# Encoder layer on one core: held small loads, split key rows, per-head cross-attention and an early block count

### What is the reference?

```python
h = x
hn = rms_norm(h, norm_mix_g)
q, k, v, u, g_a, g_s = split(hn @ w_in)                  # 1024 x 4096
lam = exp(sum(lambda_q1 * lambda_k1)) - exp(sum(lambda_q2 * lambda_k2)) + 0.2
s = einsum('bqhcd,bkhd->bhcqk', q, k) * 64 ** -0.5       # 4 heads, 2 components c of 64
p = softmax(s); w = p[:, :, 0] - lam * p[:, :, 1]; o_a = rms_norm(w @ v, subln_g) * 0.8
o_s = s5_mixer(u, a_re, a_im, log_dt, b, c, d_skip, w_glu)
h = h + (sigmoid(g_a) * (o_a @ w_branch_attn) + sigmoid(g_s) * (o_s @ w_branch_ssm)) @ w_mix_out

q = rms_norm(h) @ w_xq; k, v = split(rms_norm(mem) @ w_xkv)    # 4 heads of 256, 256 memory tokens
h = h + (softmax(q k^T / 16) @ v) @ w_xo

logits = t @ w_router + b_router                         # t = rms_norm(h), top 4 of 32 experts
for each expert e: hid = t_e @ w_e1[e] + b_e1[e]         # 1024 x 2048
    y = swiglu(hid) @ w_e2[e] + b_e2[e]                  # 1024 x 1024
out = rms_norm(h + weighted sum of y, norm_final_g)
```

### What was edited?

GpSimd's loads of the state-space parameters wait until the first half slab has landed; the lambda vectors, sub-layer gain, skip and feed-forward gain are loaded behind the C tables, and VectorE and ScalarE use the lambda vectors after the power tables. VectorE builds the input tables between the rotation of the queries and that of the keys. Keys of the two components stay in the two halves of one tile, without the zero-filled second tile, so each score matmul reads 64 rows and one copy takes the place of two. In cross-attention, scores, maxima, exponentials, scaling, transposes and values go head by head instead of by pairs, and the values of a head stand between the transposes. TensorE reads the count of extra blocks ahead of the loop over the blocks from the tenth on, and no longer after it.

```diff
@@ -474,19 +473,11 @@
             are = prep[:, 0:128].rearrange("p (d m) -> p d m", d=2)
             aim = prep[:, 128:256].rearrange("p (d m) -> p d m", d=2)
             ldt = prep[:, 256:258]
+            pool.wait_ge(s_slot[0], 16)
             pool.dma_start(are, T["ssm_a_re"].rearrange("a d g p -> g (a d) p")).then_inc(s_small, 16)
             pool.dma_start(aim, T["ssm_a_im"].rearrange("a d g p -> g (a d) p")).then_inc(s_small, 16)
             pool.dma_start(ldt, T["ssm_log_dt"].rearrange("a d g -> g (a d)"),
                            allow_slow_non_contiguous=True).then_inc(s_small, 16)
-            for i, n in enumerate(("lambda_q1", "lambda_k1", "lambda_q2", "lambda_k2")):
-                pool.dma_start(lamb[:, i * DH:(i + 1) * DH], T[n].broadcast_to([P, DH])).then_inc(s_par, 16)
-            pool.dma_start(st[:, 32:33], T["subln_g"].rearrange("a p -> p a"), allow_slow_non_contiguous=True).then_inc(s_par, 16)
-            pool.dma_start(st[:, 36:40], T["ssm_d"].rearrange("a (j p) -> p (a j)", p=P),
-                           allow_slow_non_contiguous=True).then_inc(s_par, 16)
-
-            pool.dma_start(gains[:, 3 * KD:4 * KD].rearrange("p (j r) -> p j r", j=W1_CHUNKS),
-                           T["norm_ffn_g"].rearrange("a (j p r) -> p (a j) r", p=P, j=W1_CHUNKS)).then_inc(s_par, 16)
-
             pool.wait_ge(S["graw"], 1)
             pool.wait_ge(s_slot[1], 16)
             for c, n in enumerate(("ssm_c_re", "ssm_c_im")):
@@ -494,6 +485,15 @@
                     dst = craw[:, c, :, d * NS:(d + 1) * NS]
                     src = T[n][0, d].rearrange("(j a) h p -> (a h) j p", j=4)
                     pool.dma_start(dst, src).then_inc(s_bc, 16)
+
+            for i, n in enumerate(("lambda_q1", "lambda_k1", "lambda_q2", "lambda_k2")):
+                pool.dma_start(lamb[:, i * DH:(i + 1) * DH], T[n].broadcast_to([P, DH])).then_inc(s_par, 16)
+            pool.dma_start(st[:, 32:33], T["subln_g"].rearrange("a p -> p a"), allow_slow_non_contiguous=True).then_inc(s_par, 16)
+            pool.dma_start(st[:, 36:40], T["ssm_d"].rearrange("a (j p) -> p (a j)", p=P),
+                           allow_slow_non_contiguous=True).then_inc(s_par, 16)
+
+            pool.dma_start(gains[:, 3 * KD:4 * KD].rearrange("p (j r) -> p j r", j=W1_CHUNKS),
+                           T["norm_ffn_g"].rearrange("a (j p r) -> p (a j) r", p=P, j=W1_CHUNKS)).then_inc(s_par, 16)
 
             pool.wait_ge(s_slot[3], 16)
             for c, n in enumerate(("ssm_b_re", "ssm_b_im")):
...
@@ -700,7 +700,7 @@
                 for t in range(NT):
                     for c in range(2):
                         last = pe.matmul(pt[PD][:, 512 * c + L * t:512 * c + L * (t + 1)],
-                                         qT[:, h, P * t:P * (t + 1)], (kT0, kT1)[c][:, h, :],
+                                         qT[DH * c:DH * (c + 1), h, P * t:P * (t + 1)], kT[DH * c:DH * (c + 1), h, :],
                                          start=True, stop=True)
                 last.then_inc(S["scp"], 1)
...
@@ -912,37 +912,53 @@
             pe.wait_ge(S["wcmb"], 3 * WCOMB)
             flipped_product(X, quarter(hnT, 1, 1), xq_use[1][0])
             pe.wait_ge(S["mka"], 2)
+            def cross_scores(h, u):
+
+                for t in range(NT):
+                    for m in range(2):
+                        k = 2 * h + m
+                        last = pe.matmul(pt[u][:, 512 * (h % 2) + L * t:512 * (h % 2) + L * (t + 1)], gsT[:, k, P * t:P * (t + 1)],
+                                         mkT[:, k, :], start=(m == 0), stop=(m == 1))
+                last.then_inc(S["xsp"], 1)
+
+            def turn_cross(h, u):
+
+                pe.wait_ge(S["xpn"], h + 1)
+                for k in range(NT):
+                    for t in range(NT):
+                        last = turn(pt[u][:, 512 * (h % 2) + L * k + P * t:512 * (h % 2) + L * k + P * (t + 1)],
+                                    p2[:, h, t, P * k:P * (k + 1)])
+                last.then_inc(S["xtp"], 1)
+
+            def cross_values(h, u):
+
+                for m in range(2):
+                    for k in range(NT):
+                        last = pe.matmul(pt[u][:, 512 * (h % 2) + L * m:512 * (h % 2) + L * (m + 1)],
+                                         mvn[:, k, L * h + P * m:L * h + P * (m + 1)], p2T[:, h, k],
+                                         start=(k == 0), stop=(k == NT - 1))
+                last.then_inc(S["xop"], 1)
+
             for i, u in enumerate((PB, PC)):
                 pe.wait_ge(S["comb"], COMB_XQ + 6 + i)
-                take(u, ("xmx", i + 1), ("xex", 4 * (i + 1)))
+                take(u, ("xmx", 2 * (i + 1)), ("xex", 4 * (i + 1)))
                 for hh in range(2):
-                    for t in range(NT):
-                        for m in range(2):
-                            k = 4 * i + 2 * hh + m
-                            last = pe.matmul(pt[u][:, 512 * hh + L * t:512 * hh + L * (t + 1)], gsT[:, k, P * t:P * (t + 1)],
-                                             mkT[:, k, :], start=(m == 0), stop=(m == 1))
-                last.then_inc(S["xsp"], 1)
-            for i, u in enumerate((PD, PA)):
-                take(u, ("xta", i + 1))
-                for hh in range(2):
-                    pe.wait_ge(S["xpn"], 2 * i + hh + 1)
-                    for k in range(NT):
-                        for t in range(NT):
-                            last = turn(pt[u][:, 512 * hh + L * k + P * t:512 * hh + L * k + P * (t + 1)],
-                                        p2[:, 2 * i + hh, t, P * k:P * (k + 1)])
-                last.then_inc(S["xtp"], 1)
+                    cross_scores(2 * i + hh, u)
+            take(PD, ("xta", 1))
+            take(PA, ("xta", 2))
+            turn_cross(0, PD)
+            turn_cross(1, PD)
+            turn_cross(2, PA)
             pe.wait_ge(S["comb"], COMB_MX)
-            for i, u in enumerate((PB, PC)):
-                pe.wait_ge(S["xta"], i + 1)
-                take(u, ("xoa", i + 1))
-                for hh in range(2):
-                    h = 2 * i + hh
-                    for m in range(2):
-                        for k in range(NT):
-                            last = pe.matmul(pt[u][:, 512 * hh + L * m:512 * hh + L * (m + 1)],
-                                             mvn[:, k, L * h + P * m:L * h + P * (m + 1)], p2T[:, h, k],
-                                             start=(k == 0), stop=(k == NT - 1))
-                last.then_inc(S["xop"], 1)
+            take(PB, ("xoa", 1))
+            pe.wait_ge(S["xta"], 1)
+            cross_values(0, PB)
+            turn_cross(3, PA)
+            cross_values(1, PB)
+            take(PC, ("xoa", 2))
+            pe.wait_ge(S["xta"], 2)
+            cross_values(2, PC)
+            cross_values(3, PC)
             X, Z, Y, V = bank(PD, 0), bank(PD, 1), bank(PA, 0), bank(PA, 1)
             take(PD)
             take(PA)
@@ -1237,11 +1253,11 @@
             for q in range(2):
                 for r in range(ROUND):
                     block_of(q * ROUND + r, q, r, early=q * ROUND + r)
+            pe.wait_ge(S["ovi"], 1)
+            n_extra = pe.value_load(idx[0:1, NE + EXTRA + 1:NE + EXTRA + 2], min_val=0, max_val=EXTRA)
             with pe.Fori(2, ROUNDS) as q:
                 for r in range(ROUND):
                     block_of(q * ROUND + r, q, r)
-            pe.wait_ge(S["ovi"], 1)
-            n_extra = pe.value_load(idx[0:1, NE + EXTRA + 1:NE + EXTRA + 2], min_val=0, max_val=EXTRA)
             with pe.If(n_extra > 0):
                 last_blocks()
                 pe.wait_ge(m_y, NE - 1)
...
@@ -1289,14 +1305,14 @@
                                bias=st[:, 60:61]).then_inc(S[("root0", "root")[t]], 1)
             act.wait_ge(s_small, 48)
             act.activation(prep[:, 258:260], prep[:, 256:258], ACT.Exp).then_inc(S["dtl"], 1)
-            act.wait_ge(S["lamx"], 1)
-            act.activation(st[:, 43:45], st[:, 41:43], ACT.Exp).then_inc(S["laml"], 1)
             act.wait_ge(S["mag"], 1)
             act.activation(prep[:, 640:768], prep[:, 384:512], ACT.Exp)
             act.wait_ge(S["mag"], 2)
             act.activation(prep[:, 1024:1152], prep[:, 896:1024], ACT.Sin)
             act.activation(prep[:, 1280:1408], prep[:, 1152:1280], ACT.Sin).then_inc(S["dtl"], 1)
 
+            act.wait_ge(S["lamx"], 1)
+            act.activation(st[:, 43:45], st[:, 41:43], ACT.Exp).then_inc(S["laml"], 1)
             slab_done(act, "u")
             copy(usb, unit(PA, "p (t n) -> p t n", t=NT)).then_inc(S["usb"], 1)
             act.wait_ge(S["usb"], 1)
@@ -1328,9 +1344,7 @@
             act.wait_ge(S["qkp"], 1)
             copy(t2[:, 1024:2048], unit(PD)).then_inc(S["qka"], 1)
             act.wait_ge(S["qkp"], 2)
-            act.wait_ge(S["kz"], 1)
-            copy(t3[0:DH, 0:1024], pt[PC][0:DH, :])
-            copy(big[DH:P, 0:1024], pt[PC][DH:P, :]).then_inc(S["qka"], 1)
```

(80 more changed lines are left out.)

### What does the profiler show before the change?

The page is one execution under the profiler, slowest core; times in us unless marked ns, Lnnn a source line. Parts: engine busy times, 40 slices in busy tenths (PEclk is TensorE's granted clock), DMA queues, the critical chain, the costliest instruction groups (busy, mean ns, idle before and its releaser), DMA issues.

```text
span 1286.6 us, 15121 instructions
## 1 busy us (share of the span) xinstructions
PE 1247.1 (97%) x6111; PEld 564.2 (44%) x6111; DVE 401.3 (31%) x842; ACT 171.7 (13%) x300; POOL 108.9 (8%) x107
## 2 busy tenths in 40 slices
PE   8999999999999999999999999999999999999897
PEld 4478887659553333333333333333333333333232
DVE  7478786366442111211121111121111121111111
ACT  2042333001320000000000000010000000000002
POOL 4599210020000000000000000000000000000000
PEclk9999999999999999999999999999999999999999
DMA  8643386593689999999999999999999999999995
GB/s 243 183 164 131 85 130 233 212 325 113 247 336 425 428 428 427 428 427 428 427 427 428 426 428 427 429 428 428 429 427 431 427 429 428 427 428 428 429 425 221
DMA packets 55599, 455.88 MB, mean 354 GB/s; under 512 B 4841, under 2 KB 7089, under 8 KB 30721
## 3 DMA queue, kind: packets, MB, share of 16 engines
q1 hardware_dynamic: 52736, 450.80, 85.3%
q0 software_dynamic: 1664, 3.90, 2.4%
q10 hardware_dynamic: 1152, 0.52, 0.2%
HBM read 453.07 MB, written 1.61 MB: 353 GB/s over the span
## 4 chain that ended last, share of the span: by engine, by line
PE 75%; DMA 15%; DVE 5%; ACT 3%; issue 1%; SPq 0%; DVEq 0%
PE pt L1120 27%; PE pt L1142 15%; DMA ring<-in_w_e 10%; PE pt L603 6%; PE pt L590 4%; PE pt L1046 4%; PE pt L630 4%; PE pt L568 4%; PE pt L1030 3%; DMA stage<-in_w_e 3%; PE pt L640 2%; PE pt L1111 2%; DMA stage<-in_w_xq 2%; ACT wi_ L1277 1%; DMA stage<-in_w_in 1%
## 5 line engine op out<-in xcount | busy, mean ns | idle before, releaser
L1120 PE MATMUL pt<-ring,uT_ 128*64 128x512 f32 x1264 | 282.3, 595 | 6.7 <-DMA ring<-in_w_e 5.9
L1120 PEld LDWEIGHTS pt<-ring,uT_ 128*64 128x64 f32 x1264 | 88.2, 137 | 192.4 <-issue 177.8
L2027 DVE COPY ct_<-ct_ 128x2 f32 x31 | 5.3, 169 | 452.3 <-PE pt L1120 444.9
L1142 PE MATMUL pt<-ring,wi_ 128*64 128x512 f32 x560 | 124.5, 595 | 3.7 <-ACT wi_ L1277 3.7
L1120 PE MATMUL pt<-stage,uT_ 128*64 128x512 f32 x400 | 93.0, 611 | 6.0 <-issue 3.1
L1120 PE MATMUL pt<-low,uT_ 128*64 128x512 f32 x384 | 86.3, 595 | 1.5 <-DMA low<-in_w_e 1.5
L603 PE MATMUL pt<-spare,stage 128*128 128x256 f32 x384 | 83.9, 379 | 0.0
L1463 ACT ACTIVATE wi_<-pt 128x512 f32<-128x512 f32 x32 | 19.1, 598 | 474.4 <-PE pt L1120 474.4
L2109 DVE TENSOR_SCALAR wi_<-pt 128x512 f32<-128x512 f32 x32 | 22.1, 692 | 186.5 <-PE pt L1120 186.5
L603 PEld LDWEIGHTS pt<-spare,stage 128*128 128x128 f32 x384 | 72.7, 190 | 9.8
L1142 PEld LDWEIGHTS pt<-ring,wi_ 128*64 128x64 f32 x560 | 39.0, 137 | 77.0 <-issue 72.0
(11 more groups left out here) (352 smaller groups left out, 1234.7 us busy)
## 6 DMA issues: line engine op xcount, KB each, us to landing
ring<-in_w_e SPq DMA_DIRECT2D x114, 2048.0 KB, 25.8
low<-in_w_e SPq DMA_DIRECT2D x38, 2048.0 KB, 25.4
stage<-in_w_e SPq DMA_DIRECT2D x36, 2048.0 KB, 27.3
stage<-in_w_in SPq DMA_DIRECT2D x16, 1024.0 KB, 7.1
stage<-in_w_xkv SPq DMA_DIRECT2D x8, 1024.0 KB, 5.0
ring<-in_w_mix_out SPq DMA_DIRECT2D x4, 1024.0 KB, 9.1
stage<-in_w_xq SPq DMA_DIRECT2D x4, 1024.0 KB, 17.9
ring<-in_w_xo SPq DMA_DIRECT2D x4, 1024.0 KB, 7.1
```

Of the source, the lines that this page charges most:

```text
L1120: last = pe.matmul(pt[PC][SLOTS * g:SLOTS * (g + 1), 512 * b:512 * (b + 1)], xT[:, k % 4, k // 4], ring_slot[n][:, c:c + 512], start=(k == ...
L1142: last = pe.matmul(pt[PD][SLOTS * h:SLOTS * (h + 1), at:at + 512], hidden[:, c, g], ring_slot[n][:, D * c + 512 * h:D * c + 512 * (h + 1)] ...
```

### What were the times without the change?

| what | value |
|---|---|
| time, median of 3 runs | 1287.69 us (1286.89 to 1289.15) |
| the profiled execution's own time | 1288.46 us |
| its span in the trace | 1286.6 us |
| TensorE matmul busy | 1247.1 us (97%) |
| VectorE, ScalarE, GpSimd busy | 401.3, 171.7, 108.9 us |
| moved by DMA | 455.88 MB, mean 354 GB/s |
| attention scores (L702), 128 rows, 256 columns | 32 matmul records, 379 ns each |
| cross-attention scores (L922), 128 rows, 256 columns | 32 records follow in 6.92 us on the chain |
| matmuls of 64 rows, 512 columns (L1046) | 8 records follow in 1.92 us on the chain |
| DMA traffic at the end | about 428 GB/s until 1266 us, gone by about 1270 us |

### What was expected?

Two limits were taken to alternate: TensorE, nearly always busy up to about 375 us, then the expert-weight stream at 428 GB/s. Gains of 1.3 + 1.5 + 2.4 + 4.5 = 9.7 us gave 1278 us, range 1273 to 1284.5.

### Did it help?

Run time stayed within half a per cent, down by 0.28%.

The changed kernel took 1283.09 us, median of 17 executions (1279.32 to 1287.05), the kernel before 1286.98 us, median of 17 (1283.47 to 1289.41). The ratio is 0.9972 with a 95% interval of 0.9959 to 0.9984: by this ratio 3.6 us gained (3.9 us between the two medians) where 9.7 were forecast.

A forecast was written before the change was run, and what follows sets the result against it.

The forecast's parts named there:

- the start: First projection: held small loads land the half slab earlier, but normalized tokens are ready only at about 10.7 us; 1.3 us.
- the tail: Last blocks: an early extra-block count frees up to 3.06 + 3.2 us, limited by weight chunks; 4.5 us taken.
- The stream of expert weights: Expert blocks: memory engines full at 428 GB/s; earlier stages release the stream, so their savings reach the end almost one for one.
- Attention, 1.5 us: Differential attention: one 1.0 us key copy leaves the chain and scores pair up, but the softmax chain limits; 1.5 us together.
- Cross-attention, 2.4 us: Cross-attention: the wait for the first scaled probabilities goes, since each head's maximum follows its own scores; 2.4 us.
- this rival: Before the last blocks: the stand is mostly the branch, not the count; tail gives nothing, about 1282.5 us; no chance given.
- the margin of the weights: Last blocks: their chunks land only about 5 us ahead of use, counted back from the stream's end near 1270 us.
- the sum: Whole kernel: start 1.3, attention 1.5, cross-attention 2.4 and tail 4.5 us add to 9.7 us gained.

### Why was the prediction wrong?

The forecast was 9.7 us, range 1273 to 1284.5 us. The measured median of 1283.09 us lies inside it, but the gain is 3.6 us, under half of what was forecast. (The forecast counted from 1287.69 us, a median of three; over 17 executions the kernel before has 1286.98 us.) Below, a half-clock stretch is a time in which TensorE's granted clock is at 1.2 and not 2.4 GHz, and a stand a time in which TensorE is idle. **The largest single part of the gain is the start**: with the small loads held until the first half slab is there, the first projection begins at 9.92 us instead of 12.49 us and no half-clock stretch follows it (the projections of u and of the queries take 27.70 us instead of 29.40 us), 4.3 us on TensorE. Not all of it lasts. Where cross-attention ends, the changed kernel is 5.3 us ahead of the kernel before; with the small loads alone put back at its head it was still 3.1 us ahead, so there the start is worth 2.2 us, and 3.1 us come from the rest, mostly the shorter cross-attention and the key copy. The median with the loads put back was 1283.51 us, which the intervals do not tell from the changed kernel's, so the shares are shown by the traces and not by the times. **The main cause of the shortfall is the tail**, forecast at 4.5 us and worth about 0.3 us at full clock.

1. *The stream of expert weights passes on what the stages before it save.* Right. At full clock the kernels before and after took 878.9 and 879.1 us from the end of cross-attention to the stand before the last blocks.

2. *Start, 1.3 us, from a half slab that lands sooner once the small loads are held.* Right in its mechanism, too small. It held that tokens are ready only at 10.7 us, but the first token tile is enough for the first matmuls and was there at 9.8 us: 2.57 us. The forecast had no term for the half-clock stretch behind TensorE's wait, another 1.70 us. It followed the start in the three traces whose slab landed after 12 us (before twice, and the changed kernel with its small loads back at the head) and in none of the six traces with held loads. The run that put the loads back put back their order too, so whether the holding or the order brings the slab sooner is open.

3. *Attention, 1.5 us, from one key copy less on the chain and paired scores.* The gain missed: the stretch between the end of the queries and the state-space transposes grew by 0.24 us. The copy did go. Pairing halved TensorE's work there, but VectorE's and ScalarE's chain sets the pace: with every paired score issued twice the stretch ended at the same time (147.60 against 147.57 us), and only TensorE's new stand fell, from 2.8 us to 0.5 us. What took the saved copy back was the move of the lambda vectors. ScalarE, in program order, waited for their sums until 34.8 us, then issued eight DMAs for 5.3 us, and copied the table transposes at 41.3 us, 1.5 us after they were ready. GpSimd starts on those tables, so while everything else had moved 4.3 us forward it moved by 2 us, and worked for longer beside VectorE's chain, whose step takes 1.44 us beside GpSimd and 0.70 us alone. With that one exponential moved behind the table copies, the stretch from the key copy to the transposes fell to 64.25 us, from 65.5 and 66.1 us in the two traces of the changed kernel; the median, 1282.16 us, cannot be told from the changed kernel's. The Trainium skill, "SBUF — State Buffer", section "Who interferes with whom", calls the pair of ports shared by VectorE and GpSimd an exclusive lock, taken by a VectorE operation with two SBUF inputs against a GpSimd one that reads SBUF; the 1.44 and 0.70 us of the same step agree with it.

4. *Cross-attention, 2.4 us, the wait for the first scaled probabilities.* The mechanism was right and the size off: 1.53 us (19.24 to 17.71 us). That wait went, but waits of 1.0 us for the third head's probabilities and 0.7 us for the copy of the first two heads' transposes came in. These sizes come from comparing two traces; no run changes this part alone. Reading a wait as the gain assumes that nothing stands next in line.

5. *Tail, 4.5 us: an early read of the extra-block count was to free the 3.06 us stand before the last blocks and the 3.2 us of half clock behind it, less what the weights hold back.* This is the step that failed, in three ways. First, the stand is for the most part not the count: with the count read early it is 2.25 to 2.67 us in five traces, and 3.06 and 3.27 us in the two of before (no run moves the read alone). It is the jump over the code for extra blocks: with the two conditionals taken out it was gone, and with them swapped it was gone there, and 2.0 us stood behind the last blocks, where the other traces wait 0.7 us for ScalarE. The forecast named this rival, with 1282.5 us, and gave it too little weight. The Trainium skill, "Runtime: NRT & Kernel Launch", section "Instruction fetch mechanics", says that a taken branch to a target outside the fetched window waits for a fetch of its page; the moved stand agrees, but the jumps back in the loop over the expert blocks show no such stand in these traces, so not every jump pays. Second, the half clock behind the stand was counted as if it always came. Of seven traces with that stand, two had it (6.66 and 5.26 us for the 16 matmuls, where the others took 3.65 us). Third, the margin of the weights was looked for at the last chunk, and in a trace in which TensorE ran late by just that stretch. With the conditionals taken out, TensorE waited 1.5 us for two chunks between 1220 and 1226 us, which the changed kernel does not, and briefly for the last half chunk, which landed at 1266.21 us; the span ended 0.3 us earlier, although 2.67 us of stand were gone.

6. *What the sum left out: the clock from one execution to the next.* Between two traces without half-clock stretches, but for the one at the start before, the change is worth 5.5 us; the medians are 3.9 us apart. In both kernels time goes with the mean granted clock, about 1 us for 0.001, and straight lines through all executions whose clock is known (65 before, 25 after) lie 4.9 us apart at equal clock. The median execution before was at 0.996, its best at 0.998 apart from one at 0.999; the median after was at 0.995, its best at 0.999. So the changed kernel, though freed from the stretch at the start, had no higher clock in its median: it had more of such stretches later. Where a trace caught them, they were in cross-attention, behind the stand before the last blocks, and for 4.4 us in the router. Of seven traces of the changed kernel and its variants four had the one in the router, of two of the kernel before none. That is too few to say that the change makes it likelier; why it comes there stays open.

### What carries over to other kernels?

Before a stand is put down to an instruction, find out whether it follows the instruction or the jump behind it: "issue" in the chain names neither. A gain on one engine counts only down to the next thing in line (another wait, a vector chain beside a working GpSimd, a chunk that is not there yet), so price each term against the releaser that comes next to last. And an in-order engine is held by any early wait: when loads are moved back, move what reads them back too, behind the work that others wait for.

### What was not expected of the hardware?

- The clock fell to its lower level (1.2 GHz) without any stand: in four traces it fell between about 359 and 364 us, among the router's matmuls of 32 columns. In one of them TensorE was busy for 12.00 of 12.00 us at a mean grant of 0.67. From the first w_xo product to the first expert block these four took 39.9 to 40.1 us, where it was 35.5 us at full clock.
- The same stand of 2.2 to 3.3 us before the last blocks was followed by half clock in two of seven traces, while the wait of 2.2 to 3.0 us at the start was followed by it in three of three.
- A forward jump of TensorE over unused code left it idle for 2.25 to 2.67 us ahead of the last blocks, and for 2.0 us behind them, 1.3 us more than it waits there in other traces.
